# The second feed-forward stage's up-projection by seven products of quarters, with a down-projection over 512 features behind each

**Profiler page.** One profiled execution on the slowest core, in us unless ns is written; L12 is line 12 of the kernel. 1 busy time (PEld: TensorE's weight loads), 2 busy tenths in 40 slices (PEclk: granted clock), 3 DMA queues, 4 the chain that ended last, 5 costly groups with the idle time before them and its releaser, 6 DMA issues.

```text
span 2295.2 us, 30850 instructions
## 1 busy us (share of the span) xinstructions
PE 2209.9 (96%) x12811; PEld 1930.2 (84%) x12811; DVE 1363.3 (59%) x2069; ACT 916.4 (40%) x1377; POOL 180.7 (8%) x155
## 2 busy tenths in 40 slices
PE   5989999999999899999999999999999999999998
PEld 3877888888898798888898999997878889899997
DVE  5677566556576664343356667754564545666674
ACT  3556343223255643232243444434443333433442
POOL 7220000000032100000020000002012001000000
PEclk8999999999999999999999999999999999999999
DMA  6442244555430213322312333333211332133230
GB/s 232 142 140 83 92 155 176 184 184 203 173 108 20 74 56 113 107 92 92 103 64 70 105 102 102 102 101 109 64 38 66 115 104 74 65 120 101 94 117 38
DMA packets 127728, 245.64 MB, mean 107 GB/s; under 512 B 4763, under 2 KB 36854, under 8 KB 127462
## 3 DMA queue, kind: packets, MB, share of 16 engines
q1 hardware_dynamic: 122832, 228.02, 29.4%
q0 software_dynamic: 4096, 15.28, 2.0%
q10 hardware_dynamic: 662, 0.37, 0.1%
HBM read 241.56 MB, written 2.10 MB: 106 GB/s over the span
## 4 chain that ended last, share of the span: by engine, by line
PE 83%; DVE 9%; ACT 3%; DMA 2%; issue 2%; POOL 0%; SPq 0%; DVEq 0%; ACTq 0%
PE PS L66 82%; DVE t L75 4%; ACT t L72 3%; DVE t L83 2%; DVE t L86 1%; DMA t<-in_ffn_w_dram 1%; PE PS L69 1%; DMA t<-in_w_ada_dram 1%; DVE t L79 0%; POOL t L75 0%; DVE t L92 0%; DVE t L80 0%; SPq L101 0%; DVE t L95 0%; DVEq L58 0%
## 5 line engine op out<-in xcount | busy, mean ns | idle before, releaser
L66 PE MATMUL PS<-t,t 128*128 128x256 f32 (+3 forms) x12444 | 2159.5, 337 | 54.0 <-ACT t L72 15.2
L66 PEld LDWEIGHTS PS<-t,t 128*128 128x128 f32 (+1 forms) x12444 | 1885.9, 190 | 324.7 <-issue 60.6
L72 ACT ACTIVATE t<-t 128x2048 fp32r<-128x2048 f32 (+8 forms) x663 | 605.9, 930 | 1000.8 <-DVE t L75 410.5
L75 DVE TENSOR_TENSOR t<-t,t 128x512 fp32r<-128x512 f32 (+9 forms) x640 | 730.4, 1155 | 450.1 <-ACT t L72 427.8
L72 ACT ACTIVATE t<-PS 128x512 f32<-128x512 f32 (+4 forms) x331 | 177.5, 551 | 244.1 <-PE PS L66 181.2
L75 POOL TENSOR_TENSOR t<-t,t 128x512 f32<-128x512 f32 (+2 forms) x71 | 86.6, 1220 | 1125.6 <-ACT t L72 952.3
L75 DVE TENSOR_TENSOR t<-t,PS 128x512 f32<-128x512 f32 (+2 forms) x116 | 70.9, 616 | 139.8 <-PE PS L66 134.3
L83 DVE SCALAR_TENSOR_TENSOR t<-t,t,t 128x1024 f32<-128x1024 f32 (+2 forms) x149 | 139.9, 943 | 16.8 <-DMA t<-in_w_ada_dram 11.1
L72 ACT ACTIVATE t<-t,t 128x256 fp32r<-128x256 f32 (+5 forms) x212 | 112.4, 537 | 91.1 <-DVE t L83 46.0
L83 DVE SCALAR_TENSOR_TENSOR t<-PS,t,t 128x512 f32<-128x512 f32 (+3 forms) x120 | 76.8, 642 | 95.7 <-PE PS L66 85.7
L75 DVE TENSOR_TENSOR t<-t 128x512 f32<-128x512 f32 (+4 forms) x119 | 80.9, 680 | 23.7 <-ACT t L72 23.0
(11 more groups left out here) (30 smaller groups left out, 154.1 us busy)
## 6 DMA issues: line engine op xcount, KB each, us to landing
t<-in_w_ff_dram SPq DMA_DIRECT2D x64, 1024.0 KB, 5.2
t<-in_ffn_w_dram SPq DMA_DIRECT2D x60, 1024.0 KB, 4.9
t<-in_w_ada_dram SPq DMA_DIRECT2D x36, 1024.0 KB, 5.6
t<-in_w_in_dram SPq DMA_DIRECT2D x13, 1024.0 KB, 4.9
t<-in_w_ada_dram POOLq DMA_DIRECT2D x24, 512.0 KB, 4.3
t<-in_swa_w_qkv_dram SPq DMA_DIRECT2D x6, 1024.0 KB, 5.4
t<-in_ffn_w_dram SPq DMA_DIRECT2D x8, 768.0 KB, 4.4
t<-in_w_in_dram SPq DMA_DIRECT2D x24, 256.0 KB, 3.7
```

Of the source, the lines that this page charges most:

```text
L66: return Instr(self.real and self.real.matmul(o, lhs, rhs, start=start, stop=stop, **more))
L72: return Instr(self.real and self.real.activation(o, src, func, **more))
L75: return Instr(self.real and self.real.tensor_tensor(o, a, b, op))
```

**Old kernel.**

- median of 3 runs: 2292.75 us
- profiled execution: 2297.01 us, span 2295.2 us
- TensorE busy: 2209.9 us, 96% of the span
- VectorE / ScalarE busy: 1363.3 us (59%) / 916.4 us (40%)
- second feed-forward stage, 940 to 960 us: TensorE, VectorE, ScalarE busy: 20.00, 6.74, 3.83 us of 20
- gated stage, 1380 to 1400 us: the same: 20.00, 17.96, 7.00 us of 20
- granted TensorE clock, both stretches: 1.00
- wait of TensorE at the boundary of the two stages (1189 us): 0.88 us; granted clock 0.72, 0.50 and 0.93 in the 2 us stretches from 1194 to 1200 us
- VectorE's join of a quarter, 128x512 from PSUM: 0.69 us

**Reference program.**

```python
h = modulate(x, g_mlp[i], sh2, sc2)          # rmsnorm(x, g) * (1 + scale) + shift
y = jnp.square(jax.nn.relu(h @ w_ff1[i])) @ w_ff2[i]   # 1024 -> 4096 -> 1024
x = x + gt2[:, None, :] * y
```

**Modification.** The stage now takes 1024 features in the plain way (two chunks of 512), and the other 3072 as six units of seven products. Behind each unit comes the down-projection of one earlier chunk of 512, and behind the last unit that of the three chunks left. The normed h is kept in float32 for the sums of its quarters; the shift of the modulation is added when these sums are split. ScalarE takes a quarter by Relu, Square and Copy in place of one Silu.

```diff
-        ff_plan(1, [])
+        def ff1_plan():
+            w1, w2 = wt(A["w_ff1"][1]), wt(A["w_ff2"][1])
+            square("up1", w1)
+            for q, chunks in enumerate(FDOWNS):
+                unit("s0", w1, 512 * (q + 2))
+                square("down1", w2, ks=(4,) * len(chunks), k0=4 * chunks[0])
+
+        FDOWNS = ((0,), (1,), (2,), (3,), (4,), (5, 6, 7))
+        ff1_plan()
...
         def act_t_hi(e, i, n):
             if n < 4:
                 e.wait_ge(t_sum, (i, n))
+                if i == 0 and n > 1:
+                    for k in range(4):
+                        e.activation(TH[n - 1][:, k, :], TL32[n - 1][:, k, :], ACT.Identity, bias=t_shift(n, k)).then_inc(
+                            t_hi, (i, n))
+                    return
...
         def act_take(e, u, q):
...
-            e.activation(quarter_of(GL32[s], q), src, ACT.Silu).then_inc(relu, (u, q))
+            g = quarter_of(GL32[s], q)
+            if i:
+                e.activation(g, src, ACT.Silu).then_inc(relu, (u, q))
+                return
+            e.activation(g, src, ACT.Relu).then_inc(relu, (u, q))
+            e.wait_ge(relu, (u, q))
+            e.activation(g, g, ACT.Square).then_inc(squared, (u, q))
+            e.wait_ge(squared, (u, q))
+            e.activation(quarter_of(GH[s], q), g, ACT.Copy).then_inc(hid_hi, (u, q))
...
+        def dve_late(e, u):
+            dve_low(e, u, Q11)
+            dve_low(e, u, Q21)
...
             dve_split(e, AHEAD[w0 + 6] - 1)
             dve_times(e, u, Q11)
             dve_low(e, u, Q22)
-            dve_low(e, u, Q11)
-            dve_times(e, u, Q21)
-            dve_low(e, u, Q21)
+            if i:
+                dve_low(e, u, Q11)
+                dve_times(e, u, Q21)
+                dve_low(e, u, Q21)
...
+        def pe_ff1(e, nm, nxt):
+            pe_up1(e, 0, nm)
+            pe_up1(e, 1, nm)
+            for q in range(6):
+                pe_unit(e, 0, q + 2, 0, nm)
+                for n2 in range(2):
+                    last = q == 5 and n2 == 1
+                    pe_linear(e, (("down", 1, q), n2), f_ws(q, n2), FOUR, f_of(q), x_until(("down", 1, q), 4 * n2),
+                              halves=last, mid=pe_close(e, nxt) if last else None)
+
+        def act_ff1(e, nm, nxt):
+            ws = WX["up1"]
+            act_opening(e, nm, ws[0:2])
+            act_step(e, ws[0])
+            act_up1(e, 0, 0)
+            act_up1(e, 0, 1)
+            act_step(e, ws[2])
+            act_t_hi(e, 0, 1)
+            act_t_hi(e, 0, 2)
+            act_step(e, ws[3])
+            act_t_hi(e, 0, 3)
+            act_up1(e, 1, F)
+            for q in range(6):
+                act_unit(e, 0, q + 2, 0)
+                for n2 in range(2):
+                    act_resid(e, ("down", 1, q), nxt if q == 5 else None, 4 * n2, f_ws(q, n2),
+                              halves=q == 5 and n2 == 1, weighted=True)
+
+        def dve_ff1(e, nm, nxt, before):
+            ws = WX["up1"]
+            dve_opening(e, nm, ws[0:2])
+            dve_step(e, ws[0])
+            dve_up1(e, 0, 0)
+            dve_t_sum(e, 0, 1, "ff1")
+            dve_t_sum(e, 0, 2, "ff1")
+            dve_up1(e, 0, 1)
+            dve_step(e, ws[2])
+            dve_t_sum(e, 0, 3, "ff1")
+            dve_t_lo(e, 0, 1)
+            dve_t_lo(e, 0, 2)
+            dve_step(e, ws[3])
+            dve_t_lo(e, 0, 3)
+            dve_up1(e, 1, F)
+            for q in range(6):
+                dve_unit(e, 0, q + 2, 0, nm)
+                dve_late(e, (0, q + 2, 0))
...
```

More of the change, by code:

```diff
@@ L252, in bass_two_blocks @@
         GL32 = [sb([128, 4, S], F32, AR + (16 * i + 8) * KB) for i in range(3)]
-        H32 = [sb([128, 8, S], F32, AR + 16 * i * KB) for i in (0, 2)]
+        H32 = [sb([128, 8, S], F32, AR + 16 * i * KB) for i in (0, 0, 2)]
         TH = [sb([128, 4, 256], F32R, c) for c in (AR + 48 * KB, AR + 56 * KB, o_acc)]
@@ L526, in bass_two_blocks @@
         misc, misc_act, misc_pool = count("small_dve"), count("small_act"), count("small_pool")
+        squared = count("squared_act")
         summed, t_sum, t_hi, t_lo, joined = (count(n) for n in (
@@ L1682, in bass_two_blocks @@
                         [(mod, (1, 4)), (mod, (1, 3))], lambda hf: [(acc, (("so", 1), 3, hf))], [(maxes, ("s", 15))])
-        n_glu1 = norm_of("glu1", ("down", 1, 3), lambda j: G2[:, j:j + 1], None, [(misc, "g2")],
-                         lambda hf: [(acc, (("up", 1, 3, 1), 3, F))], [(acc, ("sum", "ff1", 1))])
+        n_glu1 = norm_of("glu1", ("down", 1, 5), lambda j: G2[:, j:j + 1], None, [(misc, "g2")],
+                         lambda hf: [(acc, ("used", WX["s0"][-1] + 6))], [(acc, ("used", WX["s0"][-1] + 6))])
         n_mix = norm_of("mix", ("w2", 1, 3), lambda j: col("mix_norm", j), None, [],
@@ L1689, in bass_two_blocks @@
         n_end = norm_of("end", ("w2", 2, 3), None, None, [], None, [(acc, ("used", WX["s2"][-1] + 6))])
-        n_glu1.update(h32=H32[0])
-        n_glu2.update(h32=H32[1])
+        n_ff1.update(h32=H32[0])
+        n_glu1.update(h32=H32[1])
+        n_glu2.update(h32=H32[2])
         def pe_two_sums(e, hf):
@@ L2275, in pool_swa @@
                 pool_s_bias(e, h)
-        GATE = {1: (1, 2, 0), 2: (0, 1, 2)}
+        GATE = {0: (1, 2, 0), 1: (1, 2, 0), 2: (0, 1, 2)}
         def g_slot(i, c):
@@ L2289, in g_unit @@
         def g_unit(i, c, gate):
-            return WX[f"s{i}"][2 * (c - 2) + gate]
+            return WX[f"s{i}"][2 * (c - 2) + gate] if i else WX["s0"][c - 2]
         def w2_ws(i, blk, n2):
@@ L2309, in quarter_h, with t_shift @@
             return buf[:, 4 * r:4 * r + 4, 256 * t:256 * t + 256]
+        def t_shift(n, k):
+            return MOD[:, 1, 28 + k:29 + k] if n == 2 else SUMS[:, k:k + 1]
         def dve_t_sum(e, i, n, N):
-            h = H32[i - 1]
+            h = H32[i]
             e.wait_ge(hmul, (N, 7, 1))
@@ L2323, in dve_t_sum @@
                     e.wait_ge(x_up, ("first", 7))
+                if i == 0:
+                    e.tensor_tensor(SUMS[:, 0:4], MOD[:, 1, 28:32], MOD[:, 1, 24:28], ALU.subtract).then_inc(misc)
                 e.tensor_tensor(TL32[2][:, :, :], quarter_h(h, 1, 1), quarter_h(h, 0, 1), ALU.subtract).then_inc(
@@ L2327, in dve_t_sum @@
                 e.wait_ge(t_sum, (i, 2))
-                e.wait_ge(h_lo, (N, 6, 0))
-                e.wait_ge(h_lo_pool, (N, 7, 0))
+                if i:
+                    e.wait_ge(h_lo, (N, 6, 0))
+                    e.wait_ge(h_lo_pool, (N, 7, 0))
+                else:
+                    e.wait_ge(h_lo, (N, 7, 0))
                 e.tensor_tensor(b21, b21, TL32[1][:, :, :], ALU.subtract).then_inc(t_sum, (i, 4))
@@ L2337, in act_t_hi @@
                 e.wait_ge(t_sum, (i, 4))
-                e.wait_ge(acc, ("used", g_ws(i, 2)[1]))
-                e.activation(quarter_h(HHI, 0, 1), quarter_h(H32[i - 1], 1, 0), ACT.Copy).then_inc(t_hi, (i, 4))
+                e.wait_ge(acc, ("used", g_ws(i, 2)[1] if i else WX["up1"][3]))
+                e.activation(quarter_h(HHI, 0, 1), quarter_h(H32[i], 1, 0), ACT.Copy).then_inc(t_hi, (i, 4))
         def dve_t_lo(e, i, n):
@@ L2346, in dve_t_lo @@
                 e.wait_ge(t_sum, (i, 4))
-            if n < 4:
+            if i == 0 and n in (2, 3):
+                for k in range(4):
+                    e.scalar_tensor_tensor(TL[n - 1][:, k, :], TL32[n - 1][:, k, :], t_shift(n, k),
+                                           TH[n - 1][:, k, :].bitcast(F32), ALU.add, ALU.subtract).then_inc(t_lo, (i, n))
+            elif n < 4:
                 e.tensor_tensor(TL[n - 1][:, :, :], TL32[n - 1][:, :, :], TH[n - 1][:, :, :].bitcast(F32),
@@ L2350, in dve_t_lo @@
             else:
-                e.tensor_tensor(quarter_h(HLO, 0, 1), quarter_h(H32[i - 1], 1, 0), quarter_h(HHI, 0, 1).bitcast(F32),
+                e.tensor_tensor(quarter_h(HLO, 0, 1), quarter_h(H32[i], 1, 0), quarter_h(HHI, 0, 1).bitcast(F32),
                                 ALU.subtract).then_inc(t_lo, (i, 4))
@@ L2439, in of_h @@
                     e.wait_ge(h_hi, (nm["N"], k, t))
-                    e.wait_ge(h_lo_pool if k % 2 else h_lo, (nm["N"], k, t))
+                    e.wait_ge(h_lo_pool if nm["shift"] is None and k % 2 else h_lo, (nm["N"], k, t))
                 return quarter_h(HHI, r, t), quarter_h(HLO, r, t)
@@ L2527, in dve_low @@
             i, c, gate = u
-            if gate:
+            if gate or i == 0:
                 s = g_slot(i, c)
@@ L2650, in pool_glu_norm, with pe_up1, act_up1 @@
             pool_normed(e, nm, 1, ALL)
+        def pe_up1(e, c, nm):
+            tag = ("up", 1, c)
+            pe_linear(e, tag, WX["up1"][2 * c:2 * c + 2], FOUR, h_of(nm), lambda n, hf: (relu, (tag, n, hf)), halves=c == 0,
+                      mid=pe_open(e, nm) if c == 0 else None)
+        def act_up1(e, c, hf):
+            s = g_slot(0, c)
+            for n in range(4):
+                key = (("up", 1, c), n, hf)
+                ta.take(key, (hid_lo, key))
```

(45 more changed lines are left out.)

**After the run.** New time over old: 1.0073, so slower.

The changed kernel takes 2309.77 us (median of 6 runs, 2308.29 to 2311.27) against 2292.86 us before (6 runs, 2289.44 to 2297.04); the ratio is 1.0073, 95% interval 1.0063 to 1.0083: slower by 17 us, and outside the range that was given.

The account below looks back on a forecast made before the run. TensorE was taken to bound the second feed-forward stage. Matmuls saved, halved matmuls and six waits summed to -9.8 + 0.6 + 7.2 = -2.0 us, giving 2290.5 us, range 2280 to 2301.

Parts of the forecast that it names:

- A unit of seven products saves 1.6 us of matmul time: Second feed-forward stage: 20.16 us for a unit's products against 21.79 us plain, saving 9.8 us for six units.
- A wait of about 1.2 us behind each unit: First down weight behind a unit: ready some 6.9 us after product 4, wanted after 5.76 us; 7.2 us for six.
- The extra sums and low parts of h "just fit" beside the first 1024 features: VectorE during the first 1024 features: also makes sums and low parts of h, which just fits; no cost in the sum.
- The boundary to the gated stage stays as it is: Change-over from the second feed-forward stage to the gated stage: claimed unchanged, with no cost in the sum.
- -9.8 + 0.6: Matmul terms: 9.8 us saved by six units, 0.6 us added by halving 48 wide matmuls of the last down-projection.
- The strongest way to the slower side: Behind each of six waits, a half-clock stretch like the one that lost about 1.7 us; total about 2301 us.

**Why the prediction was wrong.**

The main cause of the slowdown is TensorE waiting for work of ScalarE and VectorE that stood too late in their queues: 6.01 us in the first unit, 7.62 us at the start of the gated stage, and 1.20 us behind each of the six units. With one order or size changed for each of the three, and the same seven products, the kernel took 2287.91 us in place of 2309.77, a ratio of 0.9983 (0.9969 to 0.9998) to the kernel before in place of 1.0073.

The prediction of 2290.5 us had four steps that matter.

- **A unit of seven products saves 1.6 us of matmul time.** Right in kind, a little large in size. A unit and its down-projection ran 42.18 us without a wait, where 20.16 + 96 x 0.227 = 41.95 us were reckoned and the plain form needs 2 x 21.79 = 43.58 us: 1.4 us saved.
- **A wait of about 1.2 us behind each unit, for the down weight copied after three operations of ScalarE in a row.** Right: 1.20 us, six times. With the copy put ahead of those three operations it fell to 0.15 us and the kernel took 2303.5 us, 6 us less than the changed kernel. With that wait a unit and its down-projection take 43.38 us, so the six units alone brought next to nothing (43.58 - 43.38 = 0.2 us each).
- **The extra sums and low parts of h "just fit" beside the first 1024 features.** This step failed: it put the cost at nothing and gave no reckoning for it. VectorE was busy 10.00 of 10 us from 860 to 870 us with those sums among other work, ScalarE began to take the results of the second 512 of these features only at 875.38 us, these pass between the two engines, 2 us a tile, and ScalarE's read of the unit's first product stood in its queue behind all that, until 887.28 us. It cost 6.01 us and another 2.3 us at half clock. With the read moved ahead of the weight copy and one split of h moved behind it, 0.34 + 0.84 us of waiting were left, the clock stayed at 1.00, and the kernel took 2302.75 us. The Trainium skill (Perfetto Trace Analysis, section Tensor Engine Instruction (MATMUL, LD_WEIGHTS)) says that ScalarE and VectorE are "strict FIFO". The trace agrees: that read began at 887.28 us, behind the weight copy of 886.32 us, though its product was done at about 879.0 us (an estimate).
- **The boundary to the gated stage stays as it is.** This step failed too, and had the largest price. The last down-projection takes three weights in place of two, and they fill all three pairs of split buffers where the kernel splits ahead. So the copy of the gated stage's first weight moved to a place in ScalarE's queue behind a part of that stage's norm: the split, done 21 us ahead before, ended at 1200.43 us, after the last down-projection's end at 1192.91 us, and the wait was 7.62 us in place of 0.88. With two chunks behind the last unit in place of three, it was 0.88 us again, and the kernel took 2303.44 us.

The stretch from the stage's first matmul into the gated stage grew by 15.6 us. Waits gave 6.0 + 7.2 + 7.7 us (7.62 + 1.15 less 0.88 + 0.15), half clock 2.3 + 1.4 us (3.1 less 1.7), and a shorter opening wait -0.5 us (1.16 against 1.43 + 0.24). That leaves -8.5 us for the matmuls, where -9.2 us were reckoned (-9.8 + 0.6). So the matmul side was near, and the waits and the half clock beside the six of 1.20 us, put at nothing, made up the rest.

The strongest way to the slower side was given as half clock behind each short wait. None of the six 1.20 us waits brought it: the granted clock is 1.00 in every 10 us window from 900 to 1190 us. The time came out slower for another reason, the two long waits.

**What to carry to other kernels.**

A saving in matmuls of some per cent is soon eaten by a few waits for operands: 9.8 us were reckoned for six units, and 20.8 us of waits came with them. So when a stage's order changes, walk through what runs ahead of TensorE at its three seams: the first use of the new form, each change-over inside the period, and the first operand of the next stage, where the questions are whether a buffer is still free for it and where its copy then stands in the queue. And reckon a helper engine's queue as a chain in its order, with the hand-overs, not only as a sum of busy time: VectorE was full from 860 to 870 us, but busy only 7.46 and 7.93 of 10 us in the next two windows, around the wait of 6.01 us.

**What the runs showed of the hardware that was not expected.**

- A matmul of 256 columns takes 120 ns and one of 512 columns 227 ns here (2.88 us for 24; 16.36 us for 72), so half the columns cost 53% of the time. On a straight line through these two points about 13 ns of each do not depend on the columns (2 x 120 - 227). That is why seven products in place of eight, 12.5% fewer columns, took only 7.5% less (20.16 us against 21.79 us). The Trainium skill (TensorE: Matmul & The Clock Gate, section Wait — 56ns, not 53.3ns?) puts the fixed part of its back-to-back matmuls at about 2.5 ns. The measurement here differs, and it decides for these matmuls, which are of fp32r and have a weight load each (13291 of either).
- Half clock came behind waits of 6.01 and 7.62 us, and also behind the boundary's 0.87 us, with windows of 0.62 and 0.69 in the run with all three edits. With only the last down-projection shortened, behind a wait of 0.88 us, the granted clock stayed at 1.00, as it did behind each wait of 1.20 us. What decides between the two was not tried.
